# One program for the first two stages of a hybrid S5 / Fourier / MoE step, with BP in four units and CP begun after the first two

**Trace summary.** The page is one execution under the profiler, slowest core; times in us unless marked ns, Lnnn a source line. Parts: engine busy times, 40 slices in busy tenths (PEclk is TensorE's granted clock), DMA queues, the critical chain, the costliest instruction groups (busy, mean ns, idle before and its releaser), DMA issues. The chain is left out here.

```text
span 1071.3 us, 14156 instructions
## 1 busy us (share of the span) xinstructions
PE 921.2 (86%) x5564; PEld 494.7 (46%) x5564; DVE 447.4 (42%) x1059; ACT 187.9 (18%) x394; POOL 116.8 (11%) x119
## 2 busy tenths in 40 slices
PE   2649319899999899997979998998998989989993
PEld 2224117576557655543654533543533535435442
DVE  3799980125981213325432332223223223223246
ACT  4210001342003300014132111111121121111112
POOL 4499960000000000000000000000000000000000
PEclk9769759799999899997989999999999999999997
DMA  9926403602105371201089989999999999999951
GB/s 268 408 84 238 157 1 119 197 2 80 40 1 189 152 289 60 117 1 59 1 362 383 427 331 427 426 418 426 409 426 426 414 427 426 425 425 427 422 227 61
DMA packets 50267, 272.50 MB, mean 254 GB/s; under 512 B 5755, under 2 KB 14363, under 8 KB 21811
## 3 DMA queue, kind: packets, MB, share of 16 engines
q1 hardware_dynamic: 48694, 267.31, 61.3%
q10 hardware_dynamic: 896, 3.46, 1.2%
q0 software_dynamic: 608, 0.80, 0.4%
HBM read 268.30 MB, written 3.24 MB: 253 GB/s over the span
## 5 line engine op out<-in xcount | busy, mean ns | idle before, releaser
L1590 PE MATMUL bank<-sb 128*32 128x512 f32 (+2 forms) x1024 | 197.3, 601 | 3.4 <-DMA sb<-w 3.4
L1590 PE MATMUL bank<-sb_W,sb 128*32 128x512 f32 (+1 forms) x448 | 91.4, 633 | 14.1 <-issue 14.1
L1611 PE MATMUL bank<-sb 128*32 128x512 f32 (+2 forms) x512 | 98.3, 596 | 2.6 <-ACT sb L1677 2.6
L1567 PE MATMUL bank<-sb_Y,sb_ST 128*128 128x512 f32 x324 | 85.6, 416 | 6.8 <-DVE sb L1949 4.8
L765 PE MATMUL bank<-early 128*128 128x384 f32 x256 | 89.8, 499 | 0.0
L1590 PEld LDWEIGHTS bank<-sb 128*32 128x32 f32 (+2 forms) x1024 | 56.3, 116 | 66.0 <-issue 65.7
L1627 PE MATMUL bank<-sb_S,sb_H 128*128 128x512 f32 (+1 forms) x336 | 78.9, 394 | 6.2 <-ACT sb_H L1712 4.0
L1755 DVE TENSOR_TENSOR sb<-sb,bank 128x512 f32<-128x512 f32 x78 | 53.6, 687 | 63.4 <-PE bank L1567 62.9
L1567 PEld LDWEIGHTS bank<-sb_Y,sb_ST 128*128 128x128 f32 x324 | 57.6, 193 | 39.8 <-issue 12.8
L1627 PEld LDWEIGHTS bank<-sb_S,sb_H 128*128 128x128 f32 x336 | 63.4, 194 | 24.7 <-issue 5.0
L1857 DVE TENSOR_TENSOR sb_Y<-bank,sb_Y 128x512 fp32r<-128x512 f32 x54 | 37.3, 691 | 72.8 <-ACT sb_Y L1682 72.7
(11 more groups left out here) (292 smaller groups left out, 1169.3 us busy)
## 6 DMA issues: line engine op xcount, KB each, us to landing
sb<-w SPq DMA_DIRECT2D x156, 1024.0 KB, 17.4
sb_W<-w SPq DMA_DIRECT2D x36, 1024.0 KB, 14.9
early<-w_ada SPq DMA_DIRECT2D x24, 1024.0 KB, 18.0
early<-w_in SPq DMA_DIRECT2D x12, 1024.0 KB, 8.6
sb<-w_out SPq DMA_DIRECT2D x1, 4096.0 KB, 17.1
sb<-ada_dram SPq DMA_DIRECT2D x6, 512.0 KB, 15.5
early<-w_proj_s SPq DMA_DIRECT2D x1, 2560.0 KB, 16.0
early<-w_glu SPq DMA_DIRECT2D x1, 2304.0 KB, 8.5
```

Of the source, the lines that this page charges most:

```text
L1567: ins = nc.tensor.matmul(bank[m % 2][:, :], ST[:, p, j * P:(j + 1) * P], YR[:, x, p % 2, 512 * h:512 * h + 512], start=p == ps[0] and x == ...
L1590: ins = nc.tensor.matmul(bank[2 + p % 2][c0:c0 + w, :], XT[:, c, P * p + c0:P * p + c0 + w], slot13[k][:, :, c, :], start=c == 0, stop=c = ...
L1611: ins = nc.tensor.matmul(bank[y_bank[p][h]][c0:c0 + w, :], hidT[:, f, c0:c0 + w], slot2[k][:, f, 512 * h:512 * h + 512], start=f == 0, sto ...
```

**Timings so far.**

| what | value |
|---|---|
| median of 3 runs | 1071.33 us (1071.26 to 1075.12) |
| profiled execution, own time | 1073.07 us |
| its span, first to last instruction | 1071.3 us |
| mean granted TensorE clock | 0.934 of full speed |
| TensorE busy | 921.2 us (86%) |
| VectorE busy | 447.4 us (42%) |
| ScalarE busy | 187.9 us (18%) |
| GpSimd busy | 116.8 us (11%) |
| DMA | 272.50 MB, mean 254 GB/s |

**Reference program.**

```python
sh1, sc1, g1, sh2, sc2, g2 = adaln(cond, w_ada, b_ada)      # silu(cond) @ w_ada + b_ada, 1024 x 6144
h = rms_norm(x, norm1_g) * (1.0 + sc1) + sh1
proj = h @ w_in              # 768 S5 inputs u | 256 Fourier inputs z | 2 x 1024 gate logits
gl = sigmoid(gate logits)
# S5, for both directions, 48 groups of 16 channels, 64 complex states each:
#   state[t] = A * state[t-1] + Bbar u[t];  y += Re(C state);  then gelu and a half-GLU
merged = gl[0] * (y_s5 @ w_proj_s5) + gl[1] * (y_f @ w_proj_f)
x = x + g1 * (merged @ w_out)
h = rms_norm(x, norm2_g) * (1.0 + sc2) + sh2
x = x + g2 * moe(h)          # 64 experts, 6 of them per token, and a shared one
```

**Patch.** The two programs become one. BP no longer exists whole. It is made in four units of 12 slices (direction 0 and 1 of the first twelve q, then of the last twelve), and two of them are in memory at a time; units 2 and 3 take the places of 0 and 1. Each half of the q range goes through the whole way: three u chunks with their turns, 12 groups (`table` and `sums`, a group is two q of one direction), three lag kernels. The 24 groups hold the same transposes and sums as the 24 turns of the q loop. The z rows lie between the turns and the groups of the second half. The gate matmuls all come after the last lag kernel. VectorE no longer copies to V or Uc; ScalarE does. GpSimd issues no DMA, waits for `bp_ok` to be 2 (units 0 and 1), and then makes CP. ScalarE starts the groups when CP's level 0 is done, because V takes the place of CT. C is loaded as rows by two DMAs of ScalarE's queue and turned by 64 small matmuls ahead of the `ada` steps; the third x tile is loaded after the copies of these. d_skip comes as rows too. The weight ring has eight slots, and the gate weights are part of its list.

```diff
+        UQ = Q // 2
-        BP = at(o_A, 12288).rearrange("p (r n s h) -> p r n s h", r=2, n=DQ, h=GH)
+        BP = at(o_A, 6144).rearrange("p (u r n s h) -> p u r n s h", u=2, r=2, n=UQ, h=GH)
...
+        items = ada_items[0:KC + 1] + [("in", 0, c) for c in range(4)] + ada_items[KC + 1:] + [("gate", 0, n) for n in range(8)]
+        slot_of = [n % 8 for n in range(KC + 1)] + [1, 2, 3, 4] + [(5, 6, 7, 0)[n % 4] for n in range(2 * (KC + 1))] + [
+            (1, 2, 3, 4, 0)[n % 5] for n in range(8)]
...
+        UNITS = [(d, half) for half in range(2) for d in range(2)]
+        GROUPS = [(u, d, half * UQ + 2 * k) for u, (d, half) in enumerate(UNITS) for k in range(UQ // 2)]
+        NG = len(GROUPS)
+        CP_M0, CP_ALL = 16, 64
...
             def _(pool):
...
-                pool.wait_ge(ct_ok, 7)
+                pool.wait_ge(ct_ok, 8)
                 pool.wait_ge(chan_ok, 1)
+                pool.wait_ge(bp_ok, 2)
...
             def _(act):
+                for r, name in enumerate(("c_re", "c_im")):
+                    act.dma_start(C_rows[:, r], i[name][0].rearrange("d (q a) h n -> (d q) (a h n)", a=2)).then_inc(s_c, 16)
...
-                for k in range(4):
+                for k in range(8):
...
                 x_tile(2)
                 squares(2)
...
+                def table_rows(n):
+                    act.wait_ge(bt_T, n + 1)
+                    if n >= 4:
+                        act.wait_ge(v_mm, n - 3)
+                    nc.scalar.activation(BT[:, n % 4].rearrange("p q r n -> p (q r n)"), bank[1 + n % 2][:, :], ACT.Copy
+                                         ).then_inc(bt_ok, 1)
+                def sum_cols(n):
+                    _, d, q = GROUPS[n]
+                    act.wait_ge(v_mm, n + 1)
+                    ps = bank[5 + n % 2][:, 0:4 * NC].rearrange("p (q r k) -> p r q k", q=2, r=2)
+                    for r in range(2):
+                        ins = nc.scalar.activation(V[:, r, d, q:q + 2, :], ps[:, r] if d == 0 else ps[:, r, :, ::-1], ACT.Copy)
+                    ins.then_inc(v_ok, 1)
...
+                ada_rows(1)
+                act.wait_ge(cp_step, CP_M0)
+                act.wait_ge(cpad_ok, 2)
+                unit_groups(0, NG // 2)
...
             def _(pe):
+                for k in range(8):
...
+                            for a in range(2):
+                                n0 = (a * GH + 8 * half + h) * NS
+                                ins = nc.tensor.matmul(bank[5 + k % 2][64 * a:64 * a + 64, cols], C_rows[:, r, n0:n0 + NS],
+                                                       ident[0:DQ, 0:DQ], start=True, stop=True)
...
+                def table(n):
+                    u, d, q = GROUPS[n]
+                    if n % (NG // 4) == 0:
+                        pe.wait_ge(bp_ok, u + 1)
...
+                u_chunk(0)
+                ada(1, 0)
...
+                turned(2)
+                unit_groups(0, NG // 2)
+                pe.wait_ge(cpad_ok, 2)
+                for f in range(3):
+                    lag_kernels(f)
+                u_chunk(3)
...
+                turned(5)
                 for j in range(NT):
+                    z_rows(j)
+                unit_groups(NG // 2, NG)
+                for f in range(3, FT):
+                    lag_kernels(f)
+                for m in range(16):
+                    gates(m)
...
             def _(dve):
+                def bp_unit(u):
+                    for m in (0, 1, 2, 4):
+                        bp_level(u, m)
+                    nc.vector.tensor_copy(tmpc[:, 0, 0:1], tmpc[:, 0, 1:2]).then_inc(bp_ok, 1)
...
+                dve.wait_ge(ct_ok, 4)
+                bp_unit(0)
                 dve.wait_ge(s_mod, 1)
...
+                bp_unit(1)
+                for f in range(3):
+                    lag_zero(f)
+                dve.wait_ge(bt_T, NG // 2)
+                bp_unit(2)
+                bp_unit(3)
+                for f in range(3, FT):
+                    lag_zero(f)
+                dve.wait_ge(v_ok, NG)
```

More of the change, by code:

```diff
@@ L244, in load @@
                     kind, b, c = items[n]
[L245 to L249, removed]
+                    before = [items[m] for m in range(n) if slot_of[m] == slot_of[n]]
+                    if before and before[-1][0] == "ada":
+                        sp.wait_ge(ring_used, ada_items.index(before[-1]) + 1)
+                    elif before and before[-1][0] == "in":
+                        sp.wait_ge(z_mm, NT)
+                    elif before:
+                        sp.wait_ge(gl_mm, 2 * before[-1][2] + 2)
                     dst = ring[slot_of[n]]
@@ L454, in _ @@
                     ada(0, c)
[L455 to L464, removed]
+                    if c == 5:
+                        pe.wait_ge(ct_ok, 8)
+                        transposed(2)
                 pe.wait_ge(ada_row, 1)
+                pe.wait_ge(chan_ok, 1)
                 pick_rows = ident.rearrange("p (j x) -> p j x", x=32)[:, :, 0:2]
@@ L474, in _, with mid_free, u_chunk @@
                 pe.wait_ge(hT_ok, 6)
[L476 to L479 removed]
+                def mid_free(kind, n):
+                    at_ = MID.index((kind, n))
+                    if at_ >= 2:
+                        before, m = MID[at_ - 2]
+                        pe.wait_ge(dict(u=u_ok, kk=kk_ok, z=z_ok)[before], m + 1)
+                def u_chunk(f):
+                    mid_free("u", f)
@@ new lines, in by_chunk @@
+                def by_chunk(f):
+                    pe.wait_ge(u_ok, f + 1)
+                    if f == 3:
+                        pe.wait_ge(bt_ok, NG // 2)
+                    elif f:
+                        pe.wait_ge(uc_ok, 2 * f)
+                    for half in range(2):
+                        for k in range(4):
+                            ins = nc.tensor.transpose(bank[1 + half][0:NC, k * P:(k + 1) * P], uT[:, f, 4 * half + k:TOK:LC], ident)
+                        ins.then_inc(uc_T, 1)
@@ new lines, in sums @@
+                def sums(n):
+                    u, d, q = GROUPS[n]
+                    pe.wait_ge(bt_ok, n + 1)
+                    if n % (NG // 2) == 0:
+                        pe.wait_ge(u2_ok, 3 if n == 0 else FT)
+                    if n >= 2:
+                        pe.wait_ge(v_ok, n - 1)
+                    for x in range(4):
+                        for a in range(2):
+                            ins = nc.tensor.matmul(bank[5 + n % 2][64 * a:64 * a + 64, x * NC:(x + 1) * NC],
+                                                   BT[:, n % 4, x // 2, x % 2, 64 * a:64 * a + 64], U[:, 2 * (q + x // 2) + a, :],
+                                                   start=True, stop=True)
+                    ins.then_inc(v_mm, 1)
@@ L486, in lag_kernels, with unit_groups @@
+                def unit_groups(n0, n1):
+                    table(n0)
+                    for n in range(n0, n1):
+                        if n + 1 < n1:
+                            table(n + 1)
+                        sums(n)
                 def lag_kernels(f):
-                    if f >= 3:
-                        pe.wait_ge(kk_ok, f - 2)
+                    mid_free("kk", f)
                     for q in range(4):
                         for n, (d, r) in enumerate(((0, 0), (0, 1), (1, 0), (1, 1))):
-                            dq = d * Q + 4 * f + q
@@ new lines, in _ @@
+                ada(2, 7)
+                ada(2, 8)
+                turned(5)
+                for j in range(NT):
+                    z_rows(j)
+                unit_groups(NG // 2, NG)
+                for f in range(3, FT):
+                    lag_kernels(f)
+                for m in range(16):
+                    gates(m)
+                pe.wait_ge(fin_ok, 1)
+                for r in range(2):
+                    ins = nc.tensor.transpose(bank[2][0:DQ, r * P:(r + 1) * P], fin[:, r], ident)
@@ new lines, in _, with kernels @@
+                ins.then_inc(fin_T, 1)
+                def kernels(f):
+                    for half in range(2):
+                        if f >= 1:
+                            pe.wait_ge(t_ok, 2 * (f - 1) + half + 1)
+                        for k in range(4):
+                            t = 4 * half + k
+                            c0 = GH * (LC - 1 - t)
+                            ins = nc.tensor.transpose(bank[4 + half][:, k * P:(k + 1) * P], KK[:, f, c0:c0 + P], ident)
+                        ins.then_inc(t_T, 1)
@@ L514, in _ @@
+                pe.wait_ge(kk_ok, FT)
+                kernels(0)
+                for f in range(FT):
+                    if f + 1 < FT:
+                        kernels(f + 1)
+                    outputs(f)
             @block.vector
@@ L641, in _ @@
                     ins.then_inc(hT_ok, 1)
-                for half in range(2):
-                    bp_level(0, 4, half)
-                dve.wait_ge(ct_ok, 7)
+                dve.wait_ge(ct_ok, 8)
                 for r in range(2):
```

548 lines of the change are left out of this document (252 added, 296 removed).

**Forecast.** It tracked the end of the gates, set by unit 3's end under GpSimd's share: 188.3+10.6+6.5+82.9 = 288.3 against 321.8, 33.5 us less. Span 1071.3 to 1037.8; predicted time 1038, range 1026 to 1056.

**Effect.** Change in run time: -3.5%.

The changed kernel takes 1034.62 us (median of 4, 1032.88 to 1036.26), against 1071.62 for the kernel before in the same comparison: a ratio of 0.9647, 95% interval 0.9622 to 0.9673. That is 37.0 us less, where 33 to 34 were predicted. The profiled execution has a span of 1034.5 us.

What follows compares the result with a forecast made beforehand.

Steps and rivals of the forecast that it cites:

- Up to the first u chunk: Start to TensorE's first u chunk: unit 0 starts later but runs alone; comes out even, 66.8 against 67.00, 3.6 either way.
- my lower bound of 34.7: ScalarE's queue: the eighth C copy is done between 34.7 and 37.9, and only then is the third x tile issued.
- To the first half's end: From the first u chunk through twelve groups and three lag kernels: VectorE can start unit 2 at 126.6.
- the 103.9 of the sum: Before the first half's groups: TensorE's 35.3 us from 66.8 give 102.1; ada rows on ScalarE bring it to 103.9.
- GpSimd's new gate: ScalarE's groups wait for CP's m=0 level, done at 97.2; claimed hidden by 6 us.
- Units 2 and 3: VectorE's second-half BP: 126.6 + 26.8 own work + 34.9 of GpSimd's share, ending at 188.3; sets the end.
- my prices: Cost to VectorE of each GpSimd CP step beside it: 1.83 us at 384 wide, 3.84 at 768 wide.
- the forgiveness that I described: Units 2 and 3: each us for which VectorE waits lets GpSimd work alone, so a late start is forgiven.
- The rival of the full lone step: Units 2 and 3: GpSimd costs VectorE its full lone step, 10.5 us more, 1048; chance 0.12.
- Tail: After unit 3: six groups 10.6, three lag kernels 6.5, 128 gate matmuls 82.9; gates end at 288.3.
- The rival of gates at the low clock: Gates after an 11 us hole: all sixteen chunks at 8.45 instead of 5.16 us add 52.6, 1091; chance 0.05.

Runs made afterwards that it cites:

- The experiment with the early tile: Changed kernel, with the third x tile's load issued after the four copies of B, ahead of the four of C: 1025.9 us, ratio 0.9555.
- the change without its last clause: Changed kernel, with GpSimd's wait for BP's first two units (`bp_ok` 2) taken out: 1017.9 us, ratio 0.9488.
- level 4 put last: Changed kernel, with GpSimd's level 4 of CP (8 steps of 768) also waiting until all four BP units are made: 1012.5 us, ratio 0.9437.
- one wait moved: In the kernel before, GpSimd starts CP only when VectorE has written gs1: 1047.2 us; in the changed kernel, GpSimd's wait for `bp_ok` 2 taken out: 1017.9 us.
- gates in the hole: Changed kernel, with gate chunks 0 to 2 placed between the groups of unit 2 and those of unit 3: 1017.2 us, ratio 0.9473.
- CP split: Changed kernel, GpSimd making 7 CP steps while VectorE waits for the third x tile, the rest after gs1, without the `bp_ok` wait: 1012.5 us, ratio 0.9427.
- CP after unit 0: Changed kernel, with GpSimd waiting for one unit of BP instead of two before CP: 1026.2 us, ratio 0.9570.
- the two with the old order: The kernel before, 1072 to 1074 us, and the same kernel with GpSimd starting CP only when VectorE has written gs1, 1047.2 us.

**Why the prediction was right, point by point.**

**Up to the first u chunk: right.** Unit 0 started at 47.1 (48), took 13.3 (13.4), and the u chunks came at 65.6 (66.8). The tile was issued at 33.35, earlier than my lower bound of 34.7, and VectorE could read it at 42.3 (43). Its late issue was paid by VectorE's lone speed, as the sum had it. The experiment with the early tile shows that the 8 us are lost to it all the same.

**To the first half's end: right in kind, 4.9 us too long.** Unit 2 started at 121.7 and not 126.6. The first table came 6.8 us earlier than the 103.9 of the sum: 1.2 from the u chunks, 3.8 because the way from the first u chunk to it took 31.5 us instead of 35.3 (turns at 0.69, chunk transposes at 1.07 and the first chunk at 7.73, which I had taken from stretches at the low clock, are half of that), and 1.8 that I had added for the ada rows. The groups gave 2.2 of it back. The sum has twelve at 1.3, 15.6 us; they took 17.8, with a wait of 1.9 us and a stretch at the low clock that the sum had not. GpSimd's new gate was hidden, by 3.9 us (its level 0 ended at 95.6, ScalarE's first table copy was at 99.5); what ScalarE still did until 99.4 was to issue the DMAs of the ada rows.

**Units 2 and 3: right.** 64.6 us against 61.7. With 4.4 steps of m=2 done, 3.6x1.83 + 8x3.84 = 37.3 us of share were left by my prices, so 64.1 with the 26.8; measured 64.6. Unit 3's end went by the forgiveness that I described: unit 2 began 4.9 us earlier and unit 3 ended 2.0 earlier.

**The rival of the full lone step: wrong, and now measured.** GpSimd alone takes 4.88 us at 768 and VectorE 2.92, which in full turns would be 7.8; side by side they take 6.79. Its share is 3.84 to 3.9, so some 1 us of its own step costs VectorE nothing. The sum by whole lone steps, 3.6x2.78 + 8x4.88 + 26.8 = 75.9 us, is 11 us longer than the 64.6 measured. As for the Trainium skill ("SBUF — State Buffer", section "SBUF: two separate sides"), the trace agrees that one engine blocks the other, but for less than the whole step as the rows show it.

**Tail: right in sum.** Six groups 12.2 (10.6, upper bound 12), lag kernels 6.2, gates 82.8 at full clock, end at 287.7 against 288.3. The hole was 19 us and not 11, because TensorE was ready at 167.5 (177 in the sum). That changed nothing but the clock behind it: five groups slow, one fast, 1.6 us more than in the sum. That the end of the gates came within 0.6 us is thus in part luck: unit 3's end was 2.0 us early, the groups behind it took most of that back, and another 2.5 us of the result fell in the last part, where nothing was forecast. The rival of gates at the low clock did not occur.

**What the prediction did not ask.** It took the late start of CP as given and found it hidden. It was hidden from the groups (3.9 us of cover, 6 in the sum) but not from units 2 and 3, where my own sum has 34.9 us of GpSimd's share on the path. The rival that was missing is the change without its last clause. It is 16.7 us faster.

**What to carry to other kernels.**

When two engines slow each other, ask for each stretch which of them is on the path, and let the other work when that one waits anyway: GpSimd's 32 lone steps of CP come to 89 us (16x1.74 + 8x2.78 + 8x4.88), and in the changed kernel they lengthen units 2 and 3, 26.8 us of VectorE's own, by 37.8 us (64.6 less 26.8); with level 4 put last it is 6.4 (121.9 to 155.1, less 26.8). A cheap test is one wait moved, in the kernel before as well as in the changed one: it showed that two thirds of the gain could be had with one line, and that a like delay is a loss in the new order. When a hole stays, either take the late engine's burden off or put independent work of the idle one into it. Here each gave 17 to 22 us.

**What the runs showed of the hardware.**

- VectorE and GpSimd go on side by side instruction by instruction, but not symmetrically in effect: beside a 192-wide step of VectorE's (1.05 us alone) GpSimd's 768-wide step grows from 4.88 to 4.98 us, while VectorE's grows from 1.05 to 4.98 (106.91 to 111.89 in the earlier trace rows). GpSimd's step in the kernel before:

```profile
...
105.19 1.47 POOL L312 TENSOR_TENSOR sb<-sb 128x768 f32<-128x768 f32 x1
...
110.17 1.47 POOL L312 TENSOR_TENSOR sb<-sb 128x768 f32<-128x768 f32 x1
...
```

- After a TensorE hole of 19 us the granted clock was 0.51 for 10.3 us of continuous work. The length of a hole alone does not tell what follows: after 3.1 us behind three chunks of gates (gates in the hole) and 1.6 us behind six groups (CP split) the clock stayed at 1.00, while after 3.4 us behind the z rows (CP after unit 0) it was 0.50 for 5 us, and after 1.9 us behind the ada steps and turns (the changed kernel) 0.62 for 4.5 us.
- In the kernels that load C by ScalarE's queue, ScalarE's first instruction (a table load) starts at 7.5 to 8.0 us, in the two with the old order at 9.9 and 10.6, all of them after the load of `c`. No run separates the loads from the rest of the change here, so the cause is open. It gained nothing at first, since the third x tile set the time.
